# Loading and normalising the last token pair's rows earlier, splitting row transfers into 112 and 4 rows, and clearing semaphores from four engines

## The diff under test

- The residual rows of the last pair are loaded while its DOWN product begins: tiles 0 to 3 into `last_near` and `last_far` (memory of operands that are no longer read), tiles 4 and 5 into the two row buffers of the earlier pairs.
- Each of the last pair's tiles is turned, added to its residual and given its statistics in two halves of 512 columns, each when its block of `out` is final: three halves in product 2, three in product 5, three in product 6 (`LAST_AT`), and three behind the last matmul (half 0 of tiles 3 to 5).
- Every load and store of 116 rows, of all pairs, becomes one of 112 and one of 4 rows.
- The semaphores are cleared by SyncE, ScalarE, VectorE and TensorE, a quarter each.

```diff
--- before.py
+++ after.py
@@ -122,8 +122,23 @@
         with self.nc.Block() as block:
             @block.sync
             def _(sp):
-                for sem in self.sems:
+                for sem in self.sems[0::4]:
                     sp.sem_clear(sem)
+
+            @block.scalar
+            def _(act):
+                for sem in self.sems[1::4]:
+                    act.sem_clear(sem)
+
+            @block.vector
+            def _(dve):
+                for sem in self.sems[2::4]:
+                    dve.sem_clear(sem)
+
+            @block.tensor
+            def _(pe):
+                for sem in self.sems[3::4]:
+                    pe.sem_clear(sem)
 
 
 def three_products(pe, out, w_hi, w_lo, x_hi, x_lo, first, last):
@@ -754,7 +769,8 @@
     ident, eps = n.sb("ident", [P, P]), n.sb("eps", [P, 1])
     stats, mean_var = n.sb("stats", [TOK, TILES_N, 2, 6]), n.sb("mean_var", [TOK, TILES_N, 2])
     small = n.sb("small", [TOK, TILES_N, 2])
-    tail = Memory(nc, ctx, "c").sb("tail", [TOK, TILES_N, D_MODEL])
+    last_near = Memory(nc, ctx, "c", 89088).sb("last_near", [TOK, 2, D_MODEL])
+    last_far = Memory(nc, ctx, "c", 114688).sb("last_far", [TOK, 2, D_MODEL])
     first_banks, second_banks, turned = project.banks[0:4], project.banks[4:8], project.wide
 
     near_in = [m.sem(f"near_in{t}") for t in range(2)]
@@ -783,7 +799,11 @@
     CHANGED = (2, 3, 4, 5)
     LAST = PAIRS - 1
     LN_AT = {0: (0, 6), 1: (1, 4), 2: (2, 1), 3: (2, 9), 4: (5, 4), 5: (6, 3)}
-    TAIL_AT = {0: 5, 1: 9, 2: 13}
+    FIRST_TILES, SECOND_TILES = range(TILES_N // 2), range(TILES_N // 2, TILES_N)
+    LAST_HALVES = [(t, 0) for t in FIRST_TILES] + [(t, 1) for t in SECOND_TILES] + [(t, 1) for t in FIRST_TILES] + [(t, 0) for t in SECOND_TILES]
+    LAST_AT = {(2, 6): (0, 0), (2, 8): (1, 0), (2, 10): (2, 0), (5, 6): (3, 1), (5, 8): (4, 1), (5, 10): (5, 1),
+               (6, 5): (0, 1), (6, 7): (1, 1), (6, 9): (2, 1)}
+    ALL_ENGINES = TOK // 16 * 16
 
     def tick(b, phase, i, r):
 
@@ -892,6 +912,21 @@
 
     def last_tile(b, tile):
         return b * TILES_N + tile
+
+    def last_half(tile, half):
+        return LAST * TILES_N + LAST_HALVES.index((tile, half)) + 1
+
+    def half_bank(tile, half):
+        return (first_banks if tile in SECOND_TILES and half == 1 else second_banks)[tile % 3]
+
+    def last_rows(tile):
+        if tile < 4:
+            return (last_near, last_far)[tile // 2][:, tile % 2, :]
+        return ln_rows(tile % 2)
+
+    def rows_in_by(b, tile):
+        number = b * TILES_N // 2 + (tile // 2 if b < LAST else 0)
+        return 16 * len(SUMMED) * UNITS_M + 32 * (number + 1)
 
     def rows_of(b, tile):
         return slice(b * 2 * HALF_TOK + tile * TOK, b * 2 * HALF_TOK + (tile + 1) * TOK)
@@ -945,17 +980,29 @@
                              (ident, io["ident"])):
                 sp.dma_start(dst[:, :], src).then_inc(consts_in, 16)
 
+        def load_rows(b, tile, rows, sem):
+            h1_rows = io["h1_rows"][tokens(b, tile), :]
+            sp.dma_start(rows[0:ALL_ENGINES, :], h1_rows[0:ALL_ENGINES, :]).then_inc(sem, 16)
+            sp.dma_start(rows[ALL_ENGINES:TOK, :], h1_rows[ALL_ENGINES:TOK, :]).then_inc(sem, 16)
+
+        def store_rows(b, tile, rows):
+            y = io["y"][rows_of(b, tile), :]
+            sp.dma_start(y[0:ALL_ENGINES, :], rows[0:ALL_ENGINES, :]).then_inc(y_out[tile % 2], 16)
+            sp.dma_start(y[ALL_ENGINES:TOK, :], rows[ALL_ENGINES:TOK, :]).then_inc(y_out[tile % 2], 16)
+
         def load_res(b, tile):
             number = last_tile(b, tile)
             if number < 2:
                 sp.wait_ge(summed, 2 * len(SUMMED) * UNITS_M)
+            elif b < LAST:
+                sp.wait_ge(y_out[tile % 2], 32 * (number // 2))
             else:
-                sp.wait_ge(y_out[tile % 2], 16 * (number // 2))
-            sp.dma_start(ln_rows(tile % 2), io["h1_rows"][tokens(b, tile), :]).then_inc(x_in[tile % 2], 16)
+                sp.wait_ge(y_out[tile % 2], 32 * (LAST * TILES_N // 2))
+            load_rows(b, tile, ln_rows(tile % 2), x_in[tile % 2])
 
         def store(b, tile):
             sp.wait_ge(y_done, last_tile(b, tile) + 1)
-            sp.dma_start(io["y"][rows_of(b, tile), :], ln_rows(tile % 2)).then_inc(y_out[tile % 2], 16)
+            store_rows(b, tile, ln_rows(tile % 2))
 
         load_quarter(0, 0, 0, near_in[0])
         for number in range(BUFFERS):
@@ -987,20 +1034,28 @@
                 for t in range(2):
                     load_quarter(b + 1, 0, t, near_in[t])
                     load_quarter(b + 1, 1, t, far_in)
+            if b == LAST and phase == DOWN:
+                if here == 8:
+                    sp.wait_ge(t_lo_done, t_by(b, UP, 6, KQ - 1))
+                    for tile in (0, 1):
+                        load_rows(b, tile, last_rows(tile), last_in)
+                if here == 10:
+                    for tile in (2, 3):
+                        load_rows(b, tile, last_rows(tile), last_in)
+                if here == 14:
+                    for tile in (4, 5):
+                        load_res(b, tile)
             load(number)
             if number >= 2 and is_summed(number - 2):
                 store_sum(number - 2)
-        sp.wait_ge(t_added, t_added_by(LAST, DOWN, 5, QUAD - 1))
-        for tile in range(TILES_N):
-            sp.dma_start(tail[:, tile, :], io["h1_rows"][tokens(LAST, tile), :]).then_inc(last_in, 16)
         for tile in range(TILES_N):
             if tile < TILES_N - 1:
                 sp.wait_ge(last_shifted, tile + 1)
             else:
                 sp.wait_ge(y_done, LAST * TILES_N + 1)
-            sp.dma_start(io["y"][rows_of(LAST, tile), :], tail[:, tile, :]).then_inc(y_out[tile % 2], 16)
+            store_rows(LAST, tile, last_rows(tile))
         for s in y_out:
-            sp.wait_ge(s, 16 * PAIRS * TILES_N // 2)
+            sp.wait_ge(s, 32 * PAIRS * TILES_N // 2)
         for p in range(BUFFERS):
             sp.wait_ge(sum_out[p], 16 * stores_before(TOTAL_UNITS - BUFFERS + p))
 
@@ -1009,7 +1064,7 @@
 
             p = tile % 2
             number = last_tile(b, tile)
-            pe.wait_ge(added, added_by(b, DOWN, 6 if b < LAST or tile >= TILES_N // 2 else 5, OQ - 1))
+            pe.wait_ge(added, added_by(b, DOWN, 6, OQ - 1))
             pe.wait_ge(combined, combined_by(b, DOWN, 4, OQ - 1))
             pass_waits(pe, passed)
             if number >= 2:
@@ -1019,8 +1074,29 @@
                 last = pe.transpose(turned[p][0:TOK, c * P:c * P + P], out[:, c, tile * TOK:tile * TOK + TOK], ident[:, :])
             last.then_inc(out_turned, 1)
 
+        def turn_half(tile, half):
+
+            if tile in SECOND_TILES and half == 1:
+                pe.wait_ge(combined, combined_by(LAST, DOWN, 4, OQ - 1))
+                pe.wait_ge(added, added_by(LAST, DOWN, 4, OQ - 1))
+            elif tile in FIRST_TILES:
+                pe.wait_ge(added, added_by(LAST, DOWN, (1, 5)[half], OQ - 1))
+            else:
+                pe.wait_ge(resid_done, last_half(FIRST_TILES[-1], 1))
+            pass_waits(pe, passed)
+            for c in range(OQ):
+                if tile in SECOND_TILES and half == 0:
+                    pe.wait_ge(added, added_by(LAST, DOWN, 6, c))
+                last = pe.transpose(half_bank(tile, half)[0:TOK, c * P:c * P + P], out[:, half * OQ + c, tile * TOK:tile * TOK + TOK], ident[:, :])
+            last.then_inc(out_turned, 1)
+
         def bank_free(b, phase, i, r):
 
+            if b == LAST and phase == DOWN and r < len(FIRST_TILES):
+                if i == 3:
+                    pe.wait_ge(resid_done, last_half(r, 0))
+                if i == 6:
+                    pe.wait_ge(resid_done, last_half(SECOND_TILES[r], 1))
             if phase == UP:
                 if i == 0 and r < 4:
                     if b:
@@ -1084,18 +1160,16 @@
             for i in PRODUCTS:
                 for r in range(TICKS):
                     down_row(b, i, r)
-                    if b == LAST and i == 6:
-                        for tile, start in TAIL_AT.items():
-                            if r == start:
-                                turn(LAST, tile)
-        for tile in range(TILES_N // 2, TILES_N):
-            turn(LAST, tile)
+                    if b == LAST and (i, r) in LAST_AT:
+                        turn_half(*LAST_AT[i, r])
+        for tile in SECOND_TILES:
+            turn_half(tile, 0)
 
     def gpsimd(pool, between):
         between[2]()
         for tile in range(TILES_N - 1):
             pool.wait_ge(last_scaled, tile + 1)
-            pool.tensor_tensor(tail[:, tile, :], tail[:, tile, :], shift[:, :], ALU.add).then_inc(last_shifted, 1)
+            pool.tensor_tensor(last_rows(tile), last_rows(tile), shift[:, :], ALU.add).then_inc(last_shifted, 1)
 
     def scalar(act, between):
         def high(half):
@@ -1153,7 +1227,7 @@
         def scale_rows(tile):
             act.wait_ge(ln_rstd, LAST * TILES_N + tile + 1)
```

(64 more changed lines are left out.)

## What the kernel has to compute

```python
def post_sublayers(h, mix, w_o, ln1_g, ln1_b, w_ff1, w_ff2, ln2_g, ln2_b):
    h = layer_norm(DEEP_ALPHA * h + mix @ w_o, ln1_g, ln1_b)
    f = jnp.square(jax.nn.relu(h @ w_ff1)) @ w_ff2      # w_ff1: 1024 x 4096, w_ff2: 4096 x 1024
    return layer_norm(DEEP_ALPHA * h + f, ln2_g, ln2_b)
```

## The kernel as it stood

| what | value |
|---|---|
| time, median of 3 | 2745.64 us (2745.07 to 2749.54) |
| the profiled execution: its time, its span | 2744.99 us, 2743.2 us |
| busy PE, DVE, ACT, POOL | 93%, 64%, 47%, 18% of the span |
| 2560 to 2600 us: PE, DVE, ACT busy, granted clock | 40.00, 35.08, 21.91 of 40 us, 1.00 |
| 2660 to 2684 us: PE, DVE busy, granted clock | 6.47, 0.38 of 24 us, 0.69 |
| the six loads of 464 KB into `tail`: first issue | 2653.14 us |
| the last of the six stores: issue | 2721.8 us |
| 2722 to 2732 us: mean busy share of the 16 DMA engines | 0.22 to 0.26 |
| 2734 to 2744 us: the same share | 0.01 |

### Profiler output for the unedited kernel

The page is one execution under the profiler, slowest core; times in us unless marked ns, Lnnn a source line. Parts: engine busy times, 40 slices in busy tenths (PEclk is TensorE's granted clock), DMA queues, the critical chain, the costliest instruction groups (busy, mean ns, idle before and its releaser), DMA issues.

```text
span 2743.2 us, 50478 instructions
## 1 busy us (share of the span) xinstructions
PE 2559.1 (93%) x18020; PEld 2429.8 (89%) x18020; DVE 1769.2 (64%) x3472; ACT 1298.4 (47%) x2923; POOL 502.5 (18%) x1206
## 2 busy tenths in 40 slices
PE   5899999996999999998898999999999999999982
PEld 4799998995788888887797999999999999999982
DVE  7653330004676667667468869968977867976865
ACT  4422241122544444553363764555675556675541
POOL 4301113104356555555000000000000000000001
PEclk9899999997899999999999999999999999999996
DMA  5322224224334444442489769765454445454431
GB/s 200 123 93 75 75 81 108 78 79 148 90 106 113 116 114 114 119 112 80 136 302 333 261 238 360 267 227 172 141 200 139 137 146 170 151 164 138 139 130 55
DMA packets 247083, 413.56 MB, mean 151 GB/s; under 512 B 79984, under 2 KB 164144, under 8 KB 244072
## 3 DMA queue, kind: packets, MB, share of 16 engines
q1 hardware_dynamic: 227320, 408.85, 45.9%
q10 hardware_dynamic: 19584, 2.36, 0.5%
HBM read 307.77 MB, written 103.37 MB: 150 GB/s over the span
## 4 chain that ended last, share of the span: by engine, by line
PE 67%; DVE 9%; DMA 5%; ACT 2%; issue 2%; SPq 1%; ACTq 0%; POOL 0%; DVEq 0%
PE a_wide_prod_pair L131 5%; PE a_inv L131 4%; PE a_inv L133 4%; PE a_fr L131 4%; PE a_inv L132 4%; PE a_fr L133 4%; PE a_fr L132 4%; PE a_wide_one_one L131 4%; PE a_wide_one_one L133 4%; PE a_wide_prod_pair L133 4%; PE a_wide_one_one L132 4%; PE a_wide_prod_pair L132 4%; PE a_wide_prod_pair L1917 2%; DMA scratch_w_sum<-c_raw 2%; DVE c_w_lo L1219 1%
## 5 line engine op out<-in xcount | busy, mean ns | idle before, releaser
L1113 ACT ACTIVATE c_w_hi<-c_raw 128x512 fp32r<-128x512 f32 x672 | 421.2, 628 | 377.7 <-PE a_fr L133 156.9
L1219 DVE TENSOR_TENSOR c_w_lo<-c_raw,c_w_hi 128x512 fp32r<-128x512 f32 x672 | 465.9, 694 | 201.2 <-ACT c_w_hi L1113 194.7
L131 PE MATMUL a_inv<-c_t_hi,c_w_hi 128*128 128x348 f32 x984 | 321.4, 327 | 30.0 <-DVE c_w_lo L1219 29.2
L131 PE MATMUL a_fr<-c_t_hi,c_w_hi 128*128 128x348 f32 x984 | 318.6, 324 | 5.3 <-DVE c_w_lo L1219 5.1
L133 PE MATMUL a_inv<-c_t_hi,c_w_lo 128*128 128x348 f32 x984 | 317.2, 322 | 0.0
L132 PE MATMUL a_inv<-c_t_lo,c_w_hi 128*128 128x348 f32 x984 | 317.1, 322 | 0.0
L133 PE MATMUL a_fr<-c_t_hi,c_w_lo 128*128 128x348 f32 x984 | 316.6, 322 | 0.0
L132 PE MATMUL a_fr<-c_t_lo,c_w_hi 128*128 128x348 f32 x984 | 316.0, 321 | 0.0
L1098 POOL TENSOR_TENSOR c_tail<-c_tail,c_shift 116x1024 f32<-116x1024 f32 x5 | 11.8, 2361 | 1355.7 <-ACT c_tail L1156 1355.7
L131 PEld LDWEIGHTS a_inv<-c_t_hi,c_w_hi 128*128 128x128 f32 x984 | 185.7, 189 | 36.7 <-DVE c_w_lo L1219 35.1
L1126 ACT ACTIVATE c_t_hi<-c_mid 128x348 fp32r<-128x348 f32 x336 | 162.1, 484 | 85.5 <-DVE c_mid L1241 55.6
(11 more groups left out here) (325 smaller groups left out, 6096.9 us busy)
## 6 DMA issues: line engine op xcount, KB each, us to landing
c_raw<-in_w_ff SPq DMA_DIRECT2D x192, 512.0 KB, 4.2
c_raw<-scratch_w_sum SPq DMA_DIRECT2D x144, 512.0 KB, 3.6
scratch_w_sum<-c_raw SPq DMA_DIRECT2D x64, 512.0 KB, 7.3
scratch_proj<-a_row SPq DMA_DIRECT2D x22, 1152.0 KB, 5.1
c_x<-in_w_ff SPq DMA_DIRECT2D x48, 512.0 KB
b_qkv<-scratch_proj SPq DMA_DIRECT2D x18, 768.0 KB, 6.2
a_raw<-in_w_in SPq DMA_DIRECT2D x23, 512.0 KB, 5.8
a_x<-in_x SPq DMA_DIRECT2D x18, 512.0 KB
```

The source lines that it names most:

```text
L131: pe.matmul(out, w_hi, x_hi, start=first, stop=False)
L1113: act.activation(w_hi[:, number % 2, ks, :], raw[:, p, ks, :], ACT.Copy).then_inc(w_hi_done, 1)
L1219: dve.tensor_tensor(w_lo[:, number % 2, ks, :], raw[:, p, ks, :], w_hi[:, number % 2, ks, :].bitcast(F32), ALU.subtract).then_inc(w_lo_don ...
```

## Expected

TensorE was taken to bound the stage up to the last pair's final product, with VectorE, stores and clearing behind it. Gains 22 + 2 + 6 + 6 + 7 less 1.5 and 3 give 38.5 us: 2707 us, range 2699 to 2715.

## Timing with the edit

The changed kernel takes 2719.05 us (median of 4, 2711.14 to 2720.39) against 2747.46 us for the kernel before beside it. The forecast was 2707 us, 2699 to 2715: the 2712.7 us lie inside, the median of the four times lies 4 us above, and the gain forecast (38.5 us) is at the upper end of the interval.

A forecast was written before the change was run, and what follows sets the result against it.

The forecast's parts named there:

- slow restart: Behind TensorE's 22.0 us stall in the last pair's final product: early loads also remove about 2 us.
- 1.5 of transposes: Last pair: transposes that move ahead of the last matmul cost 1.5 us.
- 3 for late low parts: Last pair: halves crowd VectorE, busy 35.08 of 40 us, so low parts may come late; 3 us allowed as loss.
- Last matmul to last store: Behind the last matmul: half the additions and statistics go, 3.8 us, and VectorE no longer late, some 2; together about 6.
- Behind the last store: End of span: store wait 6 us less by spreading over all transfer engines, clearing from four engines 7 us less.
- The wait for the last stores: SyncE at the end: stores spread over all sixteen transfer engines, wait falls from 10.9 to about 4.5 us, 6 less.
- Clearing: End of span: clearing semaphores from four engines leaves about 3.5 of 10.5 us, 7 us less.
- The strongest way to slower: Products 2 to 6: half tiles delay VectorE, TensorE waits at nine halves, clock drops; 45 us lost, about 2752; slower 0.02.

## Review

### Why the prediction was right in kind and too large in size

The main cause of the gain is that TensorE no longer stands 22.0 us in the last product waiting, through VectorE, for residual rows that came late and slowly. Forecast: 22.0 us and 2 us of slow restart. It held: in the changed kernel no wait on the rows is left, and with the rest of the change kept but whole tiles in place of halves the last matmul came 23.8 us sooner behind the start of the last pair than before. The prediction put it all down to the early loads. The runs show that two parts of the change each do most of it. Transfers of 112 and 4 rows alone, still issued late, cut the standstill from 22.0 to 7.2 us and took 0.9908 of the time before; early loads alone, in transfers of 116 rows, cut it to 0.4 us and took 0.9918, but held up the weight loads in products 0 and 1, which cost 5.2 us. Together they bring no second 22 us.

Why the size of a row transfer matters: loads and stores of 116 rows kept 0.22 to 0.26 of the sixteen transfer engines busy, those of 112 rows, while they ran, a share of 0.79 to 1.04. The Trainium skill, "DMA: Bandwidth & Descriptors", section "Why a DMA increments its semaphore by 16 and not by 1", says that a transfer is given the largest number of engines up to 16 that divides its slowest dimension on both sides, which is 4 for 116 rows and 16 for 112; the trace agrees, with a quarter of the engines against nearly all.

The way up to the last matmul came out 17.3 us shorter, forecast 19.5 (22 and 2, less 1.5 of transposes and 3 for late low parts). The 1.5 and 3 us, 4.5 together, were mis-sized: with the halves the last matmul came 6.5 us later than with whole tiles. Three halves behind every second tick put three of GpSimd's additions of 2.4 us close together; two of VectorE's subtractions beside them took 2.49 and 2.46 us instead of 0.69, TensorE waited 4.3 us, and then ran at a granted clock of 0.67, with 0.49 us for a matmul that otherwise takes 0.32. Without GpSimd's additions (shift left out) the last matmul came 4.5 us sooner, and with the same halves behind every fourth tick 6.0 us sooner, which leaves 0.5 us for the halves themselves. The forecast named late low parts as the risk; it did not name the spacing. The Trainium skill, "SBUF — State Buffer", section "SBUF: two separate sides", says that VectorE, in an operation with two inputs from that memory, and GpSimd share one pair of ports that one of them holds for a whole instruction; the trace agrees: the two long subtractions began 0.5 us behind an addition and each ended 0.55 us behind its end.

Last matmul to last store: forecast 6 us less, measured 2.2. This is the step that missed most. What it said of VectorE was right: half of the additions and statistics gone from the end and VectorE on time, its last operation came 14.4 us behind the last matmul instead of 20.2, 5.8 us less. But it took VectorE's end for the end of the chain. SyncE issues the stores in order of tiles, tile 4 gets its shift on GpSimd, and that addition, beside VectorE's last one, took 3.39 us; the last store left 3.6 us behind VectorE's end, where it had been 0.03. Of these 3.6 us 2.2 are the wait for that addition, and 1.4 go to issuing four transfers in a row, now that each tile is stored in two. With GpSimd's additions left out the last store left 13.1 us behind the last matmul instead of 18.0.

Behind the last store: forecast 13 us less, measured 12.3. The wait for the last stores fell from 10.9 to 3.1 us, more than the 6 us forecast. Clearing, with what surrounds it, fell from about 10.5 to 6.0 us, 4.5 us less and not the 7 us forecast; the two misses nearly cancel, so that the sum of this stretch is near by luck. The share of the clearing stands by itself between two kernels that both store in 112 and 4 rows and both wait 2.2 us for the stores: with one engine clearing 12.8 us from the last store to the end, with four 8.2. A quarter of the semaphores is not a quarter of the time, since TensorE takes 119 ns for one where SyncE takes 57, and SyncE, done with its own, waits 2.6 us for TensorE.

The halves, the largest piece of the diff, brought nothing: with whole tiles and all else kept the kernel took 0.9876 of the time before, and from the start of the last pair ended 4.0 us sooner than with halves as the change has them. With the halves of product 6 behind every fourth tick it is about the same, 470.4 us against 471.0 with whole tiles, one traced execution each.

The strongest way to slower (TensorE waiting at each of nine halves) did not come about: of those in products 2 and 5 no wait shows, of those in product 6 4.3 us.

The sum from the start of the last pair is 31.9 us instead of 38.5; the largest part of the difference is the 3.8 us missing between the last matmul and the last store. How far the times themselves moved is less sure: the start of the last pair alone stood up to 12 us apart in executions of these kernels, nearly all of it ahead of the first row transfer of this stage. Its cause is open.

### What to carry to other kernels

When an engine that runs in program order waits for a transfer, ask both when it is issued and over how many transfer engines it spreads; either can end the wait, and the second also shortens every other transfer of that shape and keeps it from holding up its neighbours. When a chain is shortened on one engine, follow the end through the other engines that still have to touch the last tiles, and through the order in which stores are issued. Where VectorE feeds TensorE, spread out in time what else it has to do and the operations of GpSimd beside it.

### What the runs showed of the hardware that was not expected

One semaphore clear takes 59.7 ns on SyncE where it clears all 157 (2733.62 to 2742.93 us in the kernel before). In the changed kernel one takes 57 ns on SyncE, 66 on ScalarE, 84 on VectorE and 119 on TensorE, so that the last of TensorE's 39 begins at 2718.07, 2.4 us behind the last of SyncE's 40, and the span ends with it at 2718.42. And an addition of GpSimd of 116 x 1024 elements, 2.3 to 2.4 us alone, took 3.39 us when it began 0.09 us behind an operation of VectorE of 1.28 us: the delay goes both ways.
